# The first two column pairs of a float32 feed-forward block: Strassen's seven products or eight block products

### What is the reference?

```python
def _swiglu(x, w_in, w_out):
    a, u = jnp.split(x @ w_in, 2, axis=-1)
    return (jax.nn.silu(a) * u) @ w_out
...
h = _layer_norm(ALPHA * h + 0.5 * _swiglu(h, ffn1_w_in[i], ffn1_w_out[i]), ln1_g[i], ln1_b[i])
```

### What does the change do?

The first two pairs are multiplied block by block: for each pair two row blocks of weights (gate and other), two parts of the contraction and two halves of the tokens, 16 products of 12 matmuls, in the order of X's quarters X11, X21, X12, X22. Their weights are split into high and low parts directly, without sums. X12 gets a form of its own, in free slots of the odd pairs and in one free tile. The two gated results per pair come straight from the banks: ScalarE takes the SiLU of one bank, VectorE multiplies it with the other. The order of the loads changes: all four weight blocks come before X21. Strassen's sums of X and of weights are made for the third pair on, and the semaphore counts are renumbered.

```diff
-START_PRODUCTS = [(0, P1), (1, P1), (0, P2), (1, P2), (0, P5), (0, P3), (1, P5), (1, P3),
-                  (0, P6), (1, P6), (0, P7), (1, P7), (0, P4), (1, P4)]
-START_FORMS = [(0, P1), (1, P1), (0, P2), (1, P2), (0, P5), (0, P4), (0, P3), (1, P5), (1, P4), (1, P3),
-               (0, P6), (1, P6), (0, P7), (1, P7)]
-LATER = [(p, j) for p in range(2, FT) for j in range(FORMS)]
-PRODUCTS = START_PRODUCTS + LATER
-PRODUCT_AT = {what: n + 1 for n, what in enumerate(PRODUCTS)}
-FORM_AT = {what: n + 1 for n, what in enumerate(START_FORMS + LATER)}
-X_ORDER = (P1, P2, P5, P3, P6, P7, P4)
+EARLY_PAIRS = 2
+EARLY_FORM = {(0, 0): P6, (0, 1): P2, (1, 0): P5, (1, 1): P4}
+X12_FORM = FORMS
+EARLY_TOKENS = {(0, 0): P1, (1, 0): P2, (0, 1): X12_FORM, (1, 1): P3}
+EARLY_BLOCKS = [(p, row, part) for part in range(2) for p in range(EARLY_PAIRS) for row in range(2)]
+EARLY_PRODUCTS = [(p, row, part, half) for half in range(2) for p, row, part in EARLY_BLOCKS]
+LATER = [(p, j) for p in range(EARLY_PAIRS, FT) for j in range(FORMS)]
+EARLY_AT = {what: n + 1 for n, what in enumerate(EARLY_PRODUCTS)}
+PRODUCT_AT = {what: len(EARLY_PRODUCTS) + n + 1 for n, what in enumerate(LATER)}
+PRODUCT_AT.update({(p, EARLY_FORM[row, part]): EARLY_AT[p, row, part, 1] for p, row, part in EARLY_BLOCKS})
+PRODUCT_AT.update({(1, j): EARLY_AT[1, 1, 0, 1] for j in (P1, P7, P3)})
+PRODUCTS = len(EARLY_PRODUCTS) + len(LATER)
+FORM_AT = {(p, EARLY_FORM[row, part]): n + 1 for n, (p, row, part) in enumerate(EARLY_BLOCKS)}
+FORM_AT.update({what: len(EARLY_BLOCKS) + n + 1 for n, what in enumerate(LATER)})
+X_ORDER = (P1, P2, X12_FORM, P3, P5, P6, P7, P4)
...
+        x12_rest = at("x12_rest", [P, 2, HALF], arena + 2 * ODD_BYTES, F32R)
+        def x_pieces(j, h):
+            if j != X12_FORM:
+                return [(XF[j][0][:, x_part(h), :], XF[j][1][:, x_part(h), :], x_part(h))]
+            if h == 0:
+                return [(odd_hi[:, P7:P3 + 1, :], odd_lo[:, P7:P3 + 1, :], x_part(0))]
+            return [(odd_hi[:, P1:P1 + 1, :], odd_lo[:, P1:P1 + 1, :], slice(2, 3)),
+                    (x12_rest[:, 0:1, :], x12_rest[:, 1:2, :], slice(3, 4))]
+        def x_tile(j, k):
+            if j != X12_FORM:
+                return XF[j][0][:, k, :], XF[j][1][:, k, :]
+            if k < 3:
+                s = (P7, P3, P1)[k]
+                return odd_hi[:, s, :], odd_lo[:, s, :]
+            return x12_rest[:, 0, :], x12_rest[:, 1, :]
...
+        def early_block(p, row, part):
+            return w_raw(p, row)[:, (left, right)[part]]
+        def early_bank(p, row, half):
+            return bank(p, ((P1, P5), (P6, P7))[row][half])
...
-                for j in (P1, P2, P4):
-                    sp.wait_ge(w_ready, FORM_AT[p - 2, j])
-                sp.wait_ge(sum_made, 4 * (p - 1))
+                if p < 2 * EARLY_PAIRS:
+                    for j in EARLY_FORM.values():
+                        sp.wait_ge(w_ready, FORM_AT[p - 2, j])
+                else:
+                    for j in (P1, P2, P4):
+                        sp.wait_ge(w_ready, FORM_AT[p - 2, j])
...
-            load_w(1, 0)
+            load_w(0, 1)
+            for kind in range(2):
+                load_w(1, kind)
             sp.dma_start(X21, K.xT_dram[bottom, :, left].rearrange("k p n -> p k n")).then_inc(x_in[2], 16)
-            load_w(0, 1)
             sp.dma_start(X12[:, :, :], K.xT_dram[top, :, right].rearrange("k p n -> p k n")).then_inc(x_in[3], 16)
             sp.wait_ge(x_in[0], 16)
             sp.dma_start(X22[:, :, :], K.xT_dram[bottom, :, right].rearrange("k p n -> p k n")).then_inc(x_in[0], 16)
-            load_w(1, 1)
             sp.dma_start(ident[:, :], K.ident_dram).then_inc(K.const_ready, 16)
             L.loads(sp)
-            for p in range(2, FT):
+            for p in range(EARLY_PAIRS):
+                next_w(p + 2)
+                sp.wait_ge(combined, u_made(p))
+                store_left(p)
+            for p in range(EARLY_PAIRS):
+                sp.wait_ge(combined, c21_made(p))
+                store_right(p)
+            for p in range(2 * EARLY_PAIRS, FT):
...
+            def early_hi(p, row, part):
+                act.wait_ge(w_in(p, row), 16)
+                act.activation(w_form(p, EARLY_FORM[row, part])[0], early_block(p, row, part), ACT.Copy).then_inc(w_high, 1)
             def x_hi(j, h):
-                act.activation(XF[j][0][:, x_part(h), :], X_RAW[j][:, x_part(h), :], ACT.Copy).then_inc(tok_high, 1)
+                for hi_tiles, _, tiles in x_pieces(j, h):
+                    ins = act.activation(hi_tiles, X_RAW[j][:, tiles, :], ACT.Copy)
+                ins.then_inc(tok_high, 1)
+            def early_silu(p, half):
+                act.wait_ge(product_done, EARLY_AT[p, 0, 1, half])
+                if p:
+                    act.wait_ge(combined, (u_made, c21_made)[half](p - 1))
+                act.activation((silu_left, silu_right)[half], early_bank(p, 0, half), ACT.Silu).then_inc((left_silu, right_silu)[half], 1)
...
-            hi(0, P1)
+            early_hi(0, 0, 0)
             for h in range(2):
                 act.wait_ge(x_in[h], 16)
                 x_hi(P1, h)
-            hi(1, P1)
+            for p, row in ((0, 1), (1, 0), (1, 1)):
+                early_hi(p, row, 0)
             act.wait_ge(x_in[2], 16)
-            x_hi(P2, 0)
-            keep_first(0)
-            x_hi(P2, 1)
-            hi(0, P2)
-            hi(1, P2)
-            keep_first(1)
-            hi(0, P5)
-            x_summed(P5, 0)
-            hi(0, P4)
-            silu_c11(0)
+            for h in range(2):
+                x_hi(P2, h)
+            for p in range(EARLY_PAIRS):
+                for row in range(2):
+                    early_hi(p, row, 1)
+            act.wait_ge(x_in[3], 16)
+            for h in range(2):
+                x_hi(X12_FORM, h)
             act.wait_ge(x_in[0], 32)
             for h in range(2):
                 x_hi(P3, h)
-            hi(0, P3)
-            hi(1, P5)
-            keep_p5(0)
+            early_silu(0, 0)
+            x_summed(P5, 0)
+            early_silu(1, 0)
             x_summed(P6, 2)
-            hi(1, P4)
-            hi(1, P3)
-            keep_p5(1)
-            hi(0, P6)
-            hi(1, P6)
+            hi(2, P1)
+            early_silu(0, 1)
+            hi(2, P6)
+            hi(2, P5)
             for h in range(2):
                 act.wait_ge(x_diff, h + 2)
                 x_hi(P7, h)
+            hi(2, P2)
+            early_silu(1, 1)
             x_summed(P4, 4)
-            hi(0, P7)
-            hi(1, P7)
-            for j in (P1, P6, P5, P2):
-                hi(2, j)
-            keep_p7(0)
-            silu_c12(0)
-            keep_p7(1)
             for j in (P7, P3, P4):
                 hi(2, j)
-            silu_c11(1)
-            silu_c12(1)
...
-            sums(0)
-            sums(1)
+            sums(2)
             for h in range(2):
                 pool.wait_ge(tok_ready, X_AT[P3, h])
                 pool.wait_ge(x_sum, 2 + h + 1)
                 part = X22[:, x_part(h), :]
                 pool.tensor_tensor(part, part, X12[:, x_part(h), :], ALU.subtract).then_inc(x_diff, 1)
-            sums(2)
-            for p in range(2):
-                right_half(p)
-                left_half(p)
-            for p in range(2, FT):
+            for p in range(EARLY_PAIRS, FT):
...
+            def early_lo(p, row, part):
+                dve.wait_ge(w_high, FORM_AT[p, EARLY_FORM[row, part]])
+                form_hi, form_lo = w_form(p, EARLY_FORM[row, part])
+                dve.tensor_tensor(form_lo, early_block(p, row, part), form_hi.bitcast(F32), ALU.subtract).then_inc(w_ready, 1)
+            def early_gated(p, half):
+                dve.wait_ge(product_done, EARLY_AT[p, 1, 1, half])
+                dve.wait_ge((left_silu, right_silu)[half], p + 1)
+                if p:
+                    dve.wait_ge((left_stored, right_stored)[half], 16 * p)
+                dve.tensor_tensor((g_left, g_right)[half], early_bank(p, 1, half), (silu_left, silu_right)[half], ALU.mult).then_inc(combined, 1)
...
-            lo(0, P1)
+            early_lo(0, 0, 0)
             x_lo(P1)
-            lo(1, P1)
+            for p, row in ((0, 1), (1, 0), (1, 1)):
+                early_lo(p, row, 0)
             x_lo(P2)
-            lo(0, P2)
-            lo(1, P2)
-            dve.wait_ge(x_in[3], 16)
+            for p in range(EARLY_PAIRS):
+                for row in range(2):
+                    early_lo(p, row, 1)
+            x_lo(X12_FORM)
+            x_lo(P3)
             for h in range(2):
                 x_less(T_raw, X12, X11, h)
-            lo(0, P5)
+            early_gated(0, 0)
             x_lo(P5)
-            lo(0, P4)
-            x_lo(P3)
-            lo(0, P3)
             for h in range(2):
                 x_less(T_raw, X22, T_raw, h)
-            lo(1, P5)
+            early_gated(1, 0)
             for h in range(2):
```

(167 more changed lines are left out.)

### What did one profiled run look like?

One profiled execution on the slowest core, in us unless ns is written; L12 is line 12 of the kernel. 1 busy time (PEld: TensorE's weight loads), 2 busy tenths in 40 slices (PEclk: granted clock), 3 DMA queues, 4 the chain that ended last, 5 costly groups with the idle time before them and its releaser, 6 DMA issues. The chain is left out here.

```text
span 1413.6 us, 17421 instructions; the slowest of 8 cores (1403.9 to 1413.6 us)
## 1 busy us (share of the span) xinstructions
PE 1348.8 (95%) x6618; PEld 1115.0 (79%) x6618; DVE 753.6 (53%) x959; ACT 580.0 (41%) x865; POOL 456.8 (32%) x313
## 2 busy tenths in 40 slices
PE   6899999999999999988988999999999999977996
PEld 5688888888888888877866998988788888855885
DVE  6854445444444544656584324325443542388996
ACT  4433333333333333465573323225432121366874
POOL 4575665555663600001037323231132000043014
PEclk8899999999999999999999999999999999999999
DMA  5232222223326755766884213204311111397993
GB/s 180 66 99 89 90 90 78 70 77 90 90 90 176 209 144 142 198 184 185 251 253 148 76 45 120 75 31 149 111 45 45 60 55 57 137 322 256 338 325 121
DMA packets 62802, 189.75 MB, mean 134 GB/s; under 512 B 8064, under 2 KB 14080, under 8 KB 62208
## 3 DMA queue, kind: packets, MB, share of 16 engines
q1 hardware_dynamic: 62576, 184.45, 41.9%
q10 hardware_dynamic: 144, 4.19, 1.0%
HBM read 176.56 MB, written 12.06 MB: 133 GB/s over the span
## 5 line engine op out<-in xcount | busy, mean ns | idle before, releaser
L117 DVE TENSOR_TENSOR w_lo<-w_raw,w_hi 128x1024 fp32r<-128x1024 f32 x154 | 196.2, 1281 | 196.0 <-ACT w_hi L112 97.6
L1144 PE MATMUL bank<-hT_hi,w_hi 128*128 128x512 f32 (+2 forms) x576 | 212.5, 369 | 2.7 <-PEq L347 2.0
L1144 PE MATMUL bank<-hT_lo,w_hi 128*128 128x512 f32 (+2 forms) x576 | 210.2, 365 | 0.0
L1144 PE MATMUL bank<-hT_hi,w_lo 128*128 128x512 f32 (+2 forms) x576 | 209.4, 364 | 0.0
L134 PE MATMUL bank<-w_hi,hT_hi 128*128 128x512 f32 x352 | 139.6, 397 | 8.6 <-DVE hT_lo L827 4.7
L135 PE MATMUL bank<-w_lo,hT_hi 128*128 128x512 f32 x352 | 138.5, 394 | 0.0
L136 PE MATMUL bank<-w_hi,hT_lo 128*128 128x512 f32 x352 | 138.4, 393 | 0.0
L112 ACT ACTIVATE w_hi<-w_raw 128x1024 fp32r<-128x1024 f32 x87 | 91.5, 1056 | 87.5 <-DMA w_raw<-in_units 75.7
L1144 PEld LDWEIGHTS bank<-hT_hi,w_hi 128*128 128x128 f32 x576 | 109.3, 190 | 22.9 <-issue 7.9
L1144 PEld LDWEIGHTS bank<-hT_hi,w_lo 128*128 128x128 f32 x576 | 109.2, 190 | 15.0
L1144 PEld LDWEIGHTS bank<-hT_lo,w_hi 128*128 128x128 f32 x576 | 109.3, 190 | 13.9
(11 more groups left out here) (321 smaller groups left out, 2931.0 us busy)
## 6 DMA issues: line engine op xcount, KB each, us to landing
w_raw<-in_units SPq DMA_DIRECT2D x222, 512.0 KB, 5.1
acc<-in_units SPq DMA_DIRECT2D x44, 512.0 KB, 11.8
more_raw<-in_units SPq DMA_DIRECT2D x24, 512.0 KB, 11.1
g_rows<-ffn_tiles SPq DMA_DIRECT2D x44, 256.0 KB, 4.5
ffn_lo_raw<-g_rows SPq DMA_DIRECT2D x22, 256.0 KB, 4.4
ffn_lo_raw<-g_rows SPq DMA_DIRECT2D x44, 128.0 KB, 4.2
acc<-in_x ACTq DMA_DIRECT2D x1, 4096.0 KB, 16.9
rows<-in_ln_rows SPq DMA_DIRECT2D x3, 1024.0 KB, 19.4
```

The lines of the kernel that those rows point to most:

```text
L117: dve.tensor_tensor(self.lo[:, ring_slot(u), :], self.raw[:, u % RAW_SLOTS, :], self.hi[:, ring_slot(u), :].bitcast(F32), ALU.subtract).th ...
L1144: ins = pe.matmul(out, (s_hi, s_hi, s_lo)[x % 3], (m_hi, m_lo, m_hi)[x % 3], start=p.opens and x == 0, stop=p.closes and x == n - 1)
```

### How fast was the old version?

| | |
|---|---|
| time, median of 3 runs | 1414.93 us (1413.48 to 1580.14) |
| profiled execution, time | 1415.38 us |
| its span on the slowest core (core 6) | 1413.6 us |
| spans of all cores | 1403.9 to 1413.6 us |
| TensorE matmul busy | 1348.8 us (95%) |
| VectorE busy | 753.6 us (53%) |
| ScalarE busy | 580.0 us (41%) |
| GpSimd busy | 456.8 us (32%) |

### Did it help?

The kernel now needs 0.96% less time.

| | before | after |
|---|---|---|
| time, median of 4 | 1414.2 us | 1401.08 us |
| its fastest execution | 1412.68 | 1398.98 |
| profiled execution, slowest core (6) | 1413.6 | 1396.9 |
| mean of the 8 cores' spans in it | 1407.4 | 1394.3 |

The ratio is 0.9904, with a 95% interval of 0.9885 to 0.9924: 11 to 16 us faster.

What follows compares the result with a forecast made beforehand. VectorE's queue was taken to hold TensorE at the start. 11.13 + 43.7 (192 x 0.227) + 1.7 + 1 put the third pair at about 57.5 us, not 70.1; about 12 us off 1414.9 gave 1403 us, range 1399.5 to 1409.

Steps and rivals of the forecast that it cites:

- The order of the loads: At the start: X21, landing at 15.3 us before, now lands near 18.5, in time for the fifth product at 23.5.
- The main cause: Before the third pair: VectorE, busy from 20 to 50 us with operand sums queued between splits, holds TensorE.
- The clock: In the 14 start products: idle time and a granted clock around 0.83 until 50 us make up 20.7 missing us.
- the start of the third pair is the start of all the rest: From 60 us on TensorE is always busy, so an earlier third pair moves everything behind it by as much.
- GpSimd's sums stretch VectorE: At the start: GpSimd's eight weight sums stretch a weight's low part on VectorE from 0.68 to 1.78 us.
- The duration of the sums of X: In VectorE's queue at the start: operand sums take up to 5.62 us for two, between the splits.
- The prediction's own sum: Start of the third pair: 11.13, plus 43.7 of matmuls, 1.7 of lower clock and 1 of waits, about 57.5 us.
- 1 us for small waits: Before the third pair: TensorE's small waits among the 16 products add 1 us.
- The lower clock of the first matmuls: At the start: the first 12 matmuls still run at the lower clock, adding 1.7 us.
- The possible 3 us given back: Third pair's forms, under the second half of the early products: some sums queue there, costing up to 3 us.
- The rival: At the start: pieces arrive out of order, clock stays low, 16 products take 4.2 us each; third pair 8 us later, 1423 us.

### Why was the prediction right, and where it was off?

The prediction said: VectorE's queue holds TensorE at the start, the block products take the sums out of that queue, so the third column pair begins at 57.5 us instead of 70.1, everything behind moves by as much, and the time is 1403 us in a range of 1399.5 to 1409. The time was 1401.08 us, and the third pair began at 56.19 us on the same core.

**The main cause.** The start of the first block was held by sums of operands, of weights on GpSimd and of X on VectorE, made while TensorE waited for low parts from VectorE. With GpSimd's eight weight sums and VectorE's six sums of X left out of the kernel before, and its 14 products and all splits kept, the third pair began at 56.2 us instead of 70.3 (medians over the cores), and the mean span of the cores at a granted clock of 0.98 or more fell by 12.7 us. The change takes these sums out of TensorE's way and begins the third pair at 55.9. The weight sums alone are worth 7.5 us, VectorE's sums of X alone 5.0, both 14.1. That the change can add two products and still be as early goes with fewer operands to split: 8 halves of weights and 4 quarters of X instead of 14 and 7 forms. No run separates this part.

**The account on core 6.** From the first matmul to the third pair it took 58.9 us before: 38.1 of work at the full rate (168 x 0.227; the prediction had 38.2 and, after, 43.7, which changes nothing), 11.1 of waits for VectorE, and 9.7 left over, nearly all of it in steps at the lower clock. After it took 45.2 us: 43.6 of work, no wait, 1.6 at the lower clock. The change pays 5.5 us for 24 more matmuls and gets back 11.1 of waits and 8.1 of clock, 13.7 in all. Two cores, 0 and 3, had the full clock from the first matmul on in this execution of the changed kernel and lost only 0.2 to 0.3 us; they are the earliest, with the third pair at 54.4 and 54.6.

**The clock** is thus a good part of the gain. In the stretches of 10 us in which TensorE waited, its mean granted clock was 0.80 to 0.83, and in the low phases its matmuls started 0.43 us apart instead of 0.227, which is the 1.2 GHz level against 2.4. After the change it was 1.00 from 20 us on, as far as it was read, to 110 us. The Trainium skill, "TensorE: Matmul & The Clock Gate", Part 1, says that the engine's clock is gated by how busy it has been. The trace agrees: behind the wait of 3.17 us that ended at 21.60 us, the steps were 0.43 us for most of the next 4 us. But not each wait costs twice. With both kinds of sums left out, a wait of 2.5 us on core 2 was followed by steps of 0.23, and that start lost 4.1 us to waits and only 2.8 beyond them.

**That the start of the third pair is the start of all the rest** held. Behind it TensorE was busy to the end of the block in both kernels, but for one wait for a low part, of 4.7 us before and 4.1 after on core 6. Later landmarks of this core came 14.5 us (at 611.8) and 14.7 us (at 1092.6) earlier. The slowest core's span fell by 16.7 us and the mean of the eight spans by 13.1. The 2 us more on core 6 arise in the last 170 us, in which the cores drift apart, to spans that differ by up to 10 us within one execution; why was not looked for.

**That GpSimd's sums stretch VectorE** held, and both sides of it were seen. Without weight sums most weight splits took 0.68 us where they had taken 1.8, and the first sum of X 2.35 where it had taken 4.54. Eight GpSimd operations put beside the changed kernel's splits stretched four halves from 2.57 to 5.1 us. Yet that load delayed the third pair by only 1.4 us; in the changed kernel each split quarter of X feeds four products, 10.9 us of TensorE, and TensorE waited 0 to 1.3 us by core. The Trainium skill, "SBUF — State Buffer", "Who interferes with whom", says that a VectorE instruction with two SBUF inputs contends with a GpSimd instruction that reads SBUF; all of these are of that kind, and the trace agrees that they slow each other.

**The duration of the sums of X** was read too literally. The prediction named 5.62 us for two as what stands in VectorE's queue. That is their duration beside a busy GpSimd; without it two cost 2.35. Leaving out VectorE's six sums gave 5.0 us at the third pair and not the 9 to 12 that their durations had promised, since splits moved into their place and were stretched instead (4.55 us for two). The prediction's own sum was not touched, because it was built from the work after the change and not from the sums taken away.

**The order of the loads** was called good enough, with X21 near 18.5 us, in time for the fifth product at 23.5. X21's split began at 17.8, that of the fourth weight block at 13.9, and their products at 23.55 and 20.8. Put alone into the kernel before, the new order brought the third pair forward by 0.6 to 2.4 us, so it is little of the gain's source. Whether the changed kernel needs it no run shows.

**The terms that missed.** The sum had 1 us for small waits, and they were zero, so the third pair came 1.3 us ahead of the forecast. The lower clock of the first matmuls cost 1.6 us on core 6, where 1.7 had been given. The possible 3 us given back, where the third pair's sums queue behind the early products, did not come: TensorE waited for none of its operands there. The forecast of 1403 was 2 us above the time because the gain was 13.1 us instead of about 12, and because the median of the kernel before, measured again with one execution more, was 1414.2 us instead of 1414.9.

That TensorE's own rate is now the only limit of the start was shown by two products made twice: 24 matmuls more put the third pair off by 5.7 us, where the rate gives 5.4.

**The rival**, that the 16 products would keep the old pace of 4.2 us each and end at 1423 us, fell: the pace was 2.7 us from the second on.

### What carries over to other kernels?

A fast algorithm that saves multiplications by sums of operands pays where its sums are hidden; at the start of this kernel, while data landed, they stood in front of the products, and plain products that take each block as it comes won although they do 8 where the other does 7. Before such a change, price the work that remains (matmuls at the fed rate, splits per product), not the work taken away. Durations read beside a busy GpSimd belong to the overlap and not to the instruction.

### What did the runs show that was not expected?

- The two partial gains, 7.5 and 5.0 us, add up to less than the gain of both, 14.1. About half of the 1.6 us more lies in the waits and half in the clock. On core 2 the granted clock from 30 to 40 us was 0.83 with the weight sums alone left out and 1.00 with both.
- With both kinds of sums left out, the start with 14 products (56.2 us) ended no earlier than that with 16 (55.9), though it has 5.4 us less of matmuls. On core 2 it still waited 3.4 us for low parts of weights. The longest of these waits ended with a split that took 2.85 us instead of 0.68, beside the one sum that was left on GpSimd, the subtraction of X12 from X22.
- The kernel before with the changed kernel's order of loads lost nothing by having X21 3 us later (at 18.2 us instead of 15.3 on core 6). On core 2 TensorE waited 7.1 us at once for a weight split behind X21's, and still reached the third pair at 68.4 us. With that order GpSimd's weight sums begin and end earlier (11.65 to 24.6 us on core 2, 16.8 to 32.9 in the kernel before), and VectorE's first sum of X and the split of it took 2.35 us for two each, where they had taken 4.5.
- Leaving out VectorE's sums of X brought the third pair forward by 5.0 us, but the mean span fell by only 2.5. What is gained at the start did not reach the end in full there, and why is open.
